# The step of eight moved from the copies of x1 to the weight reads of the gather

**Profile.** How to read it: one execution, slowest core, us unless ns; L and a number is a source line. 1 busy time by engine, 2 the same in 40 slices (tenths; PEclk the granted TensorE clock), 3 DMA queues, 4 the chain that set the end, 5 groups by cost and what they waited for, 6 DMA issues and landing times.

```text
span 603.4 us, 9522 instructions
## 1 busy us (share of the span) xinstructions
PE 530.8 (88%) x3628; PEld 387.0 (64%) x3628; DVE 290.4 (48%) x614; ACT 192.9 (32%) x363; POOL 57.5 (10%) x86
## 2 busy tenths in 40 slices
PE   4999799998999979878999998888888899588990
PEld 4999688887999978647655554444444445266770
DVE  4443866553583974885622232222222212178876
ACT  4434444442562360253321111111111121163532
POOL 2000003321535310000000000000000000000121
PEclk9999989998999989959999999999999999979995
DMA  8996247755224920492379999999999999910001
GB/s 285 366 347 203 70 121 232 236 197 202 71 71 142 354 83 0 171 421 106 140 311 416 417 418 420 418 418 418 417 417 417 417 417 409 364 67 0 2 35 52
DMA packets 51659, 151.86 MB, mean 252 GB/s; under 512 B 3104, under 2 KB 27877, under 8 KB 43296
## 3 DMA queue, kind: packets, MB, share of 16 engines
q1 hardware_dynamic: 46850, 136.93, 59.2%
q0 software_dynamic: 3728, 12.08, 6.3%
q10 hardware_dynamic: 1046, 2.37, 1.2%
HBM read 148.59 MB, written 2.90 MB: 251 GB/s over the span
## 4 chain that ended last, share of the span: by engine, by line
PE 62%; DMA 20%; DVE 9%; issue 4%; ACT 3%; SPq 1%; DVEq 1%; POOL 0%; POOLq 0%; ACTq 0%
DMA ring<-in_w_up_dram 18%; PE bank L1455 16%; PE bank L1768 10%; PE bank L1423 9%; PE bank L1781 5%; PE bank L1643 5%; PE bank L1869 2%; PE bank L1790 2%; PE bank L1401 1%; PE bank L1510 1%; PE bank L1681 1%; DMA arena<-in_x_prompt_dram 1%; DMA arena<-in_cache_v_dram 1%; ACT arena L626 1%; PE bank L1861 1%
## 5 line engine op out<-in xcount | busy, mean ns | idle before, releaser
L1768 PE MATMUL bank<-ring,arena 128*64 128x256 f32 x1024 | 123.8, 384 | 18.5 <-DMA ring<-in_w_up_dram 15.8
L1768 PEld LDWEIGHTS bank<-ring,arena 128*64 128x64 f32 x1024 | 72.7, 136 | 69.5 <-issue 31.7
L1233 DVE TENSOR_TENSOR arena<-bank,arena 128x512 f32 x32 | 22.1, 692 | 152.6 <-PE bank L1790 152.6
L1455 PE MATMUL bank<-x_high,w_high 128*128 128x320 f32 x248 | 80.7, 325 | 0.8 <-ACT arena L588 0.8
L1455 PE MATMUL bank<-x_low,w_high 128*128 128x320 f32 x248 | 77.9, 314 | 0.0
L1455 PE MATMUL bank<-x_high,w_low 128*128 128x320 f32 x248 | 77.6, 313 | 0.0
L1781 PE MATMUL bank<-ring,arena 128*64 128x512 f32 x256 | 62.0, 605 | 0.0
L880 DVE TENSOR_TENSOR w_low<-ring,w_high 128x1024 fp32r<-128x1024 f32 x32 | 40.2, 1260 | 30.1 <-ACT w_high L570 30.1
L1455 PEld LDWEIGHTS bank<-x_high,w_high 128*128 128x128 f32 x248 | 47.9, 193 | 2.5 <-issue 2.3
L1455 PEld LDWEIGHTS bank<-x_low,w_high 128*128 128x128 f32 x248 | 48.0, 193 | 0.1
L1455 PEld LDWEIGHTS bank<-x_high,w_low 128*128 128x128 f32 x248 | 47.7, 192 | 0.0
(11 more groups left out here) (301 smaller groups left out, 875.3 us busy)
## 6 DMA issues: line engine op xcount, KB each, us to landing
ring<-in_w_gate_dram SPq DMA_DIRECT2D x32, 1024.0 KB, 19.9
ring<-in_w_up_dram SPq DMA_DIRECT2D x32, 1024.0 KB, 21.9
ring<-in_w_down_dram SPq DMA_DIRECT2D x32, 1024.0 KB, 18.4
ring<-in_w_in_dram SPq DMA_DIRECT2D x16, 1024.0 KB, 10.9
arena<-in_cache_k_dram POOLq DMA_DIRECT2D x16, 256.0 KB, 4.4
arena<-in_cache_v_dram POOLq DMA_DIRECT2D x16, 256.0 KB, 3.5
ring<-in_w_o_dram SPq DMA_DIRECT2D x4, 1024.0 KB, 9.7
ring<-in_w_ple_gate_dram SPq DMA_DIRECT2D x4, 1024.0 KB, 16.1
```

What stands on the lines that cost most here:

```text
L1233: V.tensor_tensor(YsT[:, :, bass.ds(place, WIN)].rearrange("p (d c) n -> p c d n", d=2), b[:, :].rearrange("p (c d n) -> p c d n", c=4, d= ...
L1455: last = mm(bank[j % 2][:, 0:T], w[:, j % 4, k, :], x[:, k, :], start=(k == n == 0), stop=(k == KD - 1 and n == 2))
L1768: last = mm(b[WIN * f:WIN * (f + 1), 0:256].rearrange("p (s n) -> p s n", s=2), x[:, WIN * k:WIN * (k + 1)], w[:, :, k, P * f:P * (f + 1)] ...
```

**Starting point.**

| | before |
|---|---|
| median of 3 runs | 603.39 us (599.68 to 603.65) |
| the profiled execution | 605.08 us, span 603.4 us |
| busy share of the span | PE 88%, PEld 64%, DVE 48%, ACT 32% |
| busy of the 16 DMA engines, 276 to 290 us | near 0 |
| the same, 302 to 515 us | 9 tenths or more |
| chain that ended last | PE 62%, DMA 20%, DVE 9% |
| gather's matmuls | 80, in 276.1 to 293.7 us |

**Task.**

```python
x1 = layer_norm(DEEPNORM_ALPHA * x + merged @ w_o, ln1_g, ln1_b)          # 320 rows of 1024
lg = x1 @ w_rg + b_rg                       # 4 groups, the best one is taken
le = x1 @ w_re + b_re                       # 8 experts in a group, the best two are taken
for g in range(4):                          # 8 experts each: w_gate, w_up 1024x256, w_down 256x1024
    h = silu(x1 @ w_gate[g]) * (x1 @ w_up[g])
    y = y + (h * comb) @ w_down[g]
x2 = layer_norm(DEEPNORM_ALPHA * x1 + y, ln2_g, ln2_b)
```

**Modification.** The five parts keep x1's own order: the copies and differences go without a step, on both sides. The gather then picks its 128 weight columns out of a part with a step of eight elements (32 bytes). The data, the number of instructions and their order stay the same, and `PT` and `XsT` are untouched.

```diff
         def grouped(v):
             return v.rearrange("p (q k) -> p k q", k=KD)
-
-        def in_groups(v):
-            return v.rearrange("p (k q) -> p k q", k=KD)
...
-                nc.scalar.copy(in_groups(x_part[t - 1][:, :]), grouped(x1[:, t - 1, :])).then_inc(high_set, 1)
+                nc.scalar.copy(x_part[t - 1][:, :], x1[:, t - 1, :]).then_inc(high_set, 1)
...
-            nc.scalar.copy(in_groups(x_part[4][0:64, :]), grouped(x1[0:64, 2, :])).then_inc(high_set, 1)
+            nc.scalar.copy(x_part[4][0:64, :], x1[0:64, 2, :]).then_inc(high_set, 1)
...
-                V.tensor_tensor(in_groups(x_part[2 + t][:, :]), grouped(x1[:, t, :]), in_groups(x_part[t][:, :].bitcast(F32)), ALU.subtract).then_inc(low_set, 1)
+                V.tensor_tensor(x_part[2 + t][:, :], x1[:, t, :], x_part[t][:, :].bitcast(F32), ALU.subtract).then_inc(low_set, 1)
...
-            V.tensor_tensor(in_groups(x_part[4][64:P, :]), grouped(x1[0:64, 2, :]), in_groups(x_part[4][0:64, :].bitcast(F32)), ALU.subtract).then_inc(low_set, 1)
+            V.tensor_tensor(x_part[4][64:P, :], x1[0:64, 2, :], x_part[4][0:64, :].bitcast(F32), ALU.subtract).then_inc(low_set, 1)
...
-                    last = mm(gather_bank(j)[:, 0:320], x_part[part][:, P * (j % KD):P * (j % KD + 1)], PT[:, t, 320 * (j // KD):320 * (j // KD + 1)],
+                    last = mm(gather_bank(j)[:, 0:320], grouped(x_part[part][:, :])[:, j % KD, :], PT[:, t, 320 * (j // KD):320 * (j // KD + 1)],
```

**Outcome.** Change in run time: +0.9%.

The changed kernel takes 608.46 us in the median (602.61 to 610.98, 17 runs) against 602.48 us before (599.68 to 604.77, 17 runs): 6.0 us more, a ratio of 1.009 with a 95% interval of 1.0068 to 1.0113. The profiled execution took 605.98 us, with a span of 604.3 us.

A forecast was written before the change was run, and what follows sets the result against it. TensorE's gather matmuls set the pace, then the weight stream to the experts' end. 80 loads showing 72 to 130 ns (5.8 to 10.4 us), less 1.67 us, make 4 to 9, taken as 6: 609 us, range 602 to 612.

The forecast's parts named there:

- The copies and differences would gain nothing: ScalarE's copies and VectorE's differences before the gather: a copy falls from 2.08 to 1.04 us, off the path, gain zero.
- A stepped load would cost 130 ns more: Gather's weight loads on TensorE: if its reader pays ScalarE's 1.0 ns per stepped element, an estimated 130 ns per load.
- some 58 ns more would hide behind the moving columns: Gather matmuls on TensorE: of 160 ns per matmul some 58 are left to hide the load's extra time.
- 72 to 130 would show: Gather matmuls: 72 ns show per load with perfect overlap, 130 with none; 5.8 to 10.4 us over 80 loads.
- perfect overlap: Gather's weight loads: the case in which 72 ns of each load's 130 show, 5.8 us over 80 loads.
- a net loss between 4 and 9 us: Whole kernel: 5.8 to 10.4 us over 80 loads, less 1.67 us of waiting, makes 4 to 9; 6 taken.
- the wait for VectorE's pick: Ahead of the first expert: TensorE waited 1.67 us there anyway, so that much is taken off the loss.
- All 80 loads would count: Gather: all 80 loads count, since the last 30 stand before the first expert's down projection, whose slot restarts the stream.
- The strongest way to no loss: Gather's weight loads: stepped columns read at the present 0.8 ns each, loads stay hidden, time stays at 603.4 us.

**Why the prediction was right.**

The main cause of the loss is the step of 32 bytes in the gather's weight reads: a load of 128 columns takes 337 ns in place of 188, each gather matmul 250 ns in place of 160, and that alone, with the copies as before, gave 608.66 us (ratio 1.0109, 1.0063 to 1.0156), as much as the whole change (1.009, 1.0068 to 1.0113).

- **The copies and differences would gain nothing, since ScalarE and VectorE only wait longer afterwards.** Right. A copy went from 2.08 to 1.05 us and a difference from 2.03 to 1.22 us; ScalarE's wait for the router's result (the choice of experts) grew from 1.20 to 2.18 us, and VectorE's for the ranks (each row's place in its expert's list) from 2.90 to 4.47 us. With the unstepped copies alone the kernel took 600.93 us against 601.57 (ratio 0.9985, 0.996 to 1.0011), and the stretch from the first gather matmul to the products after the first down projection 27.66 us against 27.65.
- **A stepped load would cost 130 ns more, worked out from what ScalarE pays for a stepped element.** The direction was right, the size a little small: 337 - 188 = 149 ns at a step of eight. That ScalarE's price would hold for TensorE was assumed, and why it came so near was not tested: for each of its stepped elements or columns ScalarE pays 1.0 ns ((2.08 - 1.05) us / 1024), VectorE 0.8 ns ((2.03 - 1.22) us / 1024) and TensorE 1.2 ns (149 / 128).
- **A matmul takes 160 ns and a load's reading 102 (128 columns load in 188 ns, 64 in 137), so some 58 ns more would hide behind the moving columns, and 72 to 130 would show.** Right, near the end of perfect overlap: the 50 matmuls ahead of the experts took 12.53 us in place of 8.01, which is 90 ns each, and the 30 inside the first expert 7.50 in place of 4.66, 95 ns each. So 54 to 59 of the 149 ns were hidden. An estimate in the same terms: once a load's reading is longer than the 160 ns it sets the pace, 102 + 149 = 251 ns against 250 measured, and at a step of three 102 + 73 = 175 against 174.
- **Of a net loss between 4 and 9 us the forecast took 6.** That this came so close is in part luck: 6 us stand for (6 + 1.67) / 80 = 96 ns shown by each matmul, 34 of 130 hidden. The load cost 19 ns more than that and 54 to 59 were hidden, so the two misses cancelled. Its 130 ns with perfect overlap would have given 4.1 us.
- **Of the loss 1.67 us would be covered by the wait for VectorE's pick (its copy of the first expert's columns).** Right: before, TensorE waited 1.67 us there, and after the change the first expert starts right behind the gather. The sum by measured terms is 4.52 + 2.84 - 1.67 = 5.7 us, against 6.0 us between the medians and a forecast of about 6 on top of 603.4.
- **All 80 loads would count.** Right. With the step in the 30 inside the first expert alone the ratio was 1.005 (1.0024 to 1.0076), and the stretch from the first expert's start to the products after its down projection grew from 17.97 to 20.82 us. And it reaches the end whole: from those products to the end of the last expert it was 219.93 us before, 219.76 after and 219.6 to 219.7 in the four traces of the experiments, whether the gather was slow or not. The reason given, that the slot which the down projection frees restarts the stream of weights, fits this: in the kernel before, the gate and up products waited 15.8 us in all for weights from HBM.
- **The strongest way to no loss, a weight reader that takes stepped columns at its usual pace, did not come about** at a step of eight; it would have at a step of two, where the load took 195 ns. With steps of 1, 2, 3, 4, 6 and 8 in six jobs of one kernel the loads took 188, 195, 261, 330, 320 and 338 ns. The price came between steps 2 and 4 (66 and then 69 ns more) and stayed nearly level from 4 on (320 to 338 ns); what sets it was not shown.

**What to carry to other kernels.**

Where a stepped access has to be paid by one engine or another, give it to the one that waits: here ScalarE and VectorE pay 1.0 and 0.8 us per tile in time they would spend waiting, while TensorE pays 90 to 95 ns on each of 80 matmuls of the path. Before weights are read with a step, look at how wide it is: in the loads of 128 columns here a step of two elements of 4 bytes was as good as free (7 ns more), a step of three took 73 ns longer, steps of four, six and eight took 132 to 150 ns longer, and 54 to 59 of the 149 ns at a step of eight were hidden behind matmuls of 320 moving columns. The price measured on one engine's stepped read was a usable first estimate for another's in this one case (130 ns for 149).

**What the runs showed of the hardware that was not expected.**

- In weight loads of 128 columns, five at each step, steps of 4, 6 and 8 elements of 4 bytes took about the same (330, 320 and 338 ns), and 2 hardly longer than none (195 against 188).
- Two traces of the same unchanged part differ by up to 3.4 us in when a stage begins, and the pause behind the last expert was 1.87 us in one trace (whose next pause was 1.45 us longer than that of the kernel before) and 4.59 to 4.70 us in five others: a comparison of two spans would have put this change at 0.9 us instead of 6.0.
- TensorE's granted clock was 0.50 from 260 to 270 us in the kernel before, a stretch that holds its wait of 3.9 us for ScalarE; in the run with the step in the last 30 matmuls it stood at 1.00 at 268 to 270 us and fell back to 0.50 at 272 to 274 us, although TensorE was busy throughout from 266 us on, and the first gather matmuls ran at that level.
